# Experts, further blocks and combining of an MoE layer: three instruction blocks with barriers, written as one block with semaphores

## The chip, the cores and the metric

One Trainium2 chip, one of its NeuronCores. The metric is the device time of one execution in microseconds (us), the median of several runs. The engines are named as in the profile: PE (TensorE matmul), PEld (TensorE weight load), DVE (VectorE), ACT (ScalarE), POOL (GpSimd), SP (SyncE). A q behind a name (ACTq, PEldq) marks an instruction of that engine's sequencer, such as a wait, a branch, a register operation or the issue of a DMA.

## What is computed

One step of a hybrid decoder layer for 1024 prompt tokens and 32 sample tokens (8 sequences of 4). The token mixer (gated DeltaNet and sliding-window attention) stands ahead of it and is not touched. Behind it comes the mixture of experts, cut here to what matters:

```python
def moe_ffn(h, ids, weights, w_gate, w_up, w_down):   # h: (1056, 1024), two experts per token
    ...   # rows sorted by expert, each expert's rows padded to blocks of MOE_BLOCK = 128
    def expert_block(args):
        xblk, e = args
        return (jax.nn.silu(xblk @ w_gate[e]) * (xblk @ w_up[e])) @ w_down[e]
    yb = lax.map(expert_block, (xb, block_e)).reshape(P, D)
    y = jnp.zeros((N + 1, D), h.dtype).at[slot_tok].add(yb * slot_w[:, None])
    return y[:N]
...
    f = moe_ffn(hf, ids, weights, w_gate, w_up, w_down).reshape(B, T, D)
    x = x + gt2 * rmsnorm(f, g_ffn_post)
```

There are 32 experts with EXPERT_FF = 512 and D_MODEL = 1024, all in float32.

## The kernel before

The last part of the program, `channel_mixer` (L2929), calls three functions one after the other. Each opens a block of its own, and between two blocks all five engines meet at a barrier: every engine drains and signals, POOL collects the signals and releases all. So no engine begins the next block before the slowest has ended this one.

**Experts** (`experts`, L2456 to L2713). 33 rounds: the first block of 128 rows of each of the 32 experts, and one round (`over`) for the first further block of an expert that has more than 128 rows. In a round SP loads six units of 1 MB of weights (L2508), POOL gathers 128 token rows from HBM by index (L2540), ACT and DVE split weights and activations into a rounded high part and a rest (L2611, L2669), PE multiplies in three products (L2566, L2577), ACT copies the result out of PSUM (L2631) and stores it to the scratch `expert_out_scratch` in HBM (L2633). At the end ACT waits until its last two stores have landed. The tiles are two sets of six weight units, four tiles `ex_wh` for the high parts, and smaller ones.

**Further blocks** (`overflow_experts`, L2716 to L2831). Up to 15 more blocks for experts that are longer still. Each engine loads their number, `more`, from the tile `over` into a register (L2738, a TENSOR_LOAD), loops five times (L2739), and in each pass branches over a body of three blocks if there are no such blocks (L2740):

```python
            more = eng.value_load(c.over[0:1, NOV:NOV + 1], min_val=0, max_val=NOV - 1)
            with eng.Fori(0, (NOV - 1) // GROUP) as i:
                with eng.If(i * GROUP < more):
                    for m in range(GROUP):
```

SP also issues here, ahead of its loop, two loads for combining: `cb_gate` (L2749) and `cb_gpost` (L2750), 512 KB each. ACT writes one element of `ov_th` (L2812) ahead of its loop. L2745 is the barrier at the end of this block.

**Combining** (`combine`, L2834 to L2926). Nine tiles of tokens, `t` = 0 to 8, the last of 32 rows. For each, POOL gathers the two expert rows of each token from `expert_out_scratch` (L2872; four pairs of buffers `cb_y1`, `cb_y2`), ACT scales the first by its weight (`first`, L2881), DVE adds the weighted second into `cb_f` (`joined`, L2906), ACT forms the root of the mean square (`root`, L2886 to L2890), DVE scales and adds the residual (`out`, L2914, L2916), and SP stores the tile (L2861). SP first issues eight small loads of the sample tokens' gate (L2857). DVE first multiplies `cb_gate` by `cb_gpost` (L2918). ACT loads an activation table first (L2876). The order of each engine is as written: ACT does `first(0)`, `first(1)`, then `root(0)`; DVE does `joined(0)`, `joined(1)`, then `out(0)`.

Of the kernel before, what the change touches and what calls it, by code (L numbers as in the profile page):

```python
# [6 lines left out]
ALU = mybir.AluOpType  # L7
# [2448 lines left out]
def experts(nc, c, w_gate, w_up, w_down):  # L2456


    with ExitStack() as ctx:
# [8 lines left out]
        xh, xl = (k.sb(f"ex_{n}", [P, D], F32R) for n in ("xh", "xl"))  # L2468
        th, two, gu = (k.sb("ex_" + n, [P, FF]) for n in ("th", "two", "gu"))
        ah, al = (k.sb("ex_" + n, [P, FF], F32R) for n in ("ah", "al"))  # L2470
# [5 lines left out]
            "used", "w_high", "w_low", "idx", "turned", "x_high", "x_low", "tanhed", "two", "prod", "aturned", "a_high", "a_low", "y_copied"))  # L2476

# [26 lines left out]
        with nc.Block() as block:  # L2504
            @block.sync
            def _(sp):
# [23 lines left out]
                downs(NR - 2, 1, over)  # L2530

            @block.gpsimd
            def _(pool):
# [14 lines left out]
                gather(NR - 1, 0)  # L2548

            @block.tensor  # L2550
            def _(pe):
# [51 lines left out]
                downs(NR - 1, 0)  # L2603

            @block.scalar
            def _(act):
# [107 lines left out]


def overflow_experts(nc, c, g_post, w_gate, w_up, w_down):  # L2716


    with ExitStack() as ctx:
        k = Kit(nc, ctx)  # L2720
        wg, wu = k.sb("ov_wg", [P, KD, FF]), k.sb("ov_wu", [P, KD, FF])
        wd = k.sb("ov_wd", [P, FF // P, D])
        idx = k.sb("ov_idx", [P, 1], U32)
        seen = k.sb("ov_seen", [1, 1])
        x, xT, y = (k.sb("ov_" + n, [P, D]) for n in ("x", "xT", "y"))
        th, two, gu, actT = (k.sb("ov_" + n, [P, FF]) for n in ("th", "two", "gu", "actT"))
        TT = [k.psum(f"ov_T{b}") for b in range(2)]
        pg, pu, pa = k.psum("ov_gate"), k.psum("ov_up"), k.psum("ov_aT")
        pd = k.psum("ov_down", (P, D))
        w_loaded, x_loaded, stored, idxs, turned, t_act, t_dve, ups, tanhed, twos, prods, aturned, a_out, downed, y_act, y_dve = (k.sem("ov_" + n) for n in (  # L2730
            "w_loaded", "x_loaded", "stored", "idx", "turned", "t_act", "t_dve", "up", "tanhed", "two", "prod", "aturned", "a_out", "downed", "y_act", "y_dve"))

        GROUP = 3
        assert (NOV - 1) % GROUP == 0

        def blocks(eng, body, done=None):

            more = eng.value_load(c.over[0:1, NOV:NOV + 1], min_val=0, max_val=NOV - 1)  # L2738
            with eng.Fori(0, (NOV - 1) // GROUP) as i:  # L2739
                with eng.If(i * GROUP < more):  # L2740
                    for m in range(GROUP):
                        body(i * GROUP + m, eng.value_load(c.over[0:1, bass.ds(i * GROUP + (m + 1), 1)], min_val=0, max_val=NE - 1))
                    if done:
                        done(i)
        with nc.Block() as block:  # L2745
            @block.sync
            def _(sp):
                at = slice(5 * D, 6 * D)
                sp.dma_start(c.gate[:, 0, :], c.mod[0:1, at].to_broadcast([P, D])).then_inc(c.gate_loaded, 16)  # L2749
                sp.dma_start(c.gpost[:], g_post[0:1, :].to_broadcast([P, D])).then_inc(c.gate_loaded, 16)  # L2750

                def body(n, e):
                    sp.wait_ge(downed, n)
                    sp.dma_start(wg[:], pmajor(w_gate[0, bass.ds(e, 1)].rearrange("a k n -> (a k) n"))).then_inc(w_loaded, 16)
                    sp.dma_start(wu[:], pmajor(w_up[0, bass.ds(e, 1)].rearrange("a k n -> (a k) n"))).then_inc(w_loaded, 16)
                    sp.dma_start(wd[:], kmajor(w_down[0, bass.ds(e, 1)].rearrange("a k n -> (a k) n"))).then_inc(w_loaded, 16)
                blocks(sp, body)

            @block.gpsimd
            def _(pool):  # L2760
                def body(n, e):
                    pool.wait_ge(turned, n)
                    nc.gpsimd.tensor_copy(idx[:], c.ids[:, bass.ds(n + (NE + 1), 1)]).then_inc(idxs, 1)
                    pool.wait_ge(idxs, n + 1)
                    nc.gpsimd.tensor_tensor(seen[:], c.bias[0:1, 0:1], c.bias[0:1, 0:1], ALU.add)
                    pool.indirect_dma_start(x[:], None, c.h2[:], bass.IndirectOffsetOnAxis(ap=idx[:, 0:1], axis=0)).then_inc(x_loaded, 16)
                blocks(pool, body)

            @block.tensor
            def _(pe):  # L2770
                def body(n_, e):
                    pe.wait_ge(x_loaded, n_ * 16 + 16)
                    for n in range(KD):
                        last = nc.tensor.transpose(TT[n // 4][:, (n % 4) * P:(n % 4 + 1) * P], x[:, n * P:(n + 1) * P], c.ident[:])
                    last.then_inc(turned, 1)
                    pe.wait_ge(t_act, n_ + 1)
                    pe.wait_ge(t_dve, n_ + 1)
                    pe.wait_ge(w_loaded, n_ * 48 + 48)
                    for w, dst in ((wg, pg), (wu, pu)):
                        for n in range(KD):  # L2780
                            last = nc.tensor.matmul(dst[:], xT[:, n * P:(n + 1) * P], w[:, n, :], start=(n == 0), stop=(n == KD - 1))
                    last.then_inc(ups, 1)
                    pe.wait_ge(prods, n_ + 1)
                    for n in range(FF // P):
                        last = nc.tensor.transpose(pa[:, n * P:(n + 1) * P], gu[:, n * P:(n + 1) * P], c.ident[:])
                    last.then_inc(aturned, 1)
                    pe.wait_ge(a_out, n_ + 1)
                    pe.wait_ge(y_act, n_)
                    pe.wait_ge(y_dve, n_)
                    for h in range(2):  # L2790
                        for n in range(FF // P):
                            last = nc.tensor.matmul(pd[:, h * 512:(h + 1) * 512], actT[:, n * P:(n + 1) * P], wd[:, n, h * 512:(h + 1) * 512],
                                                    start=(n == 0), stop=(n == FF // P - 1))
                    last.then_inc(downed, 1)
                blocks(pe, body)

            @block.scalar
            def _(act):
                def body(n, e):
                    act.wait_ge(turned, n + 1)  # L2800
                    nc.scalar.activation(xT[:, 0:512], TT[0][:], ACT.Copy).then_inc(t_act, 1)
                    act.wait_ge(ups, n + 1)
                    nc.scalar.activation(th[:], pg[:], ACT.Tanh, scale=0.5).then_inc(tanhed, 1)
                    act.wait_ge(aturned, n + 1)
                    nc.scalar.activation(actT[:], pa[:], ACT.Copy).then_inc(a_out, 1)
                    act.wait_ge(downed, n + 1)
                    act.wait_ge(stored, n * 16 + 16)
                    nc.scalar.activation(y[:, 0:512], pd[:, 0:512], ACT.Copy).then_inc(y_act, 1)
                    act.wait_ge(y_act, n + 1)
                    act.wait_ge(y_dve, n + 1)  # L2810
                    act.dma_start(c.yb[bass.ds(n * P + (NE + 1) * P, P), :], y[:]).then_inc(stored, 16)
                nc.scalar.activation(th[0:1, 0:1], c.bias[0:1, 0:1], ACT.Copy).then_inc(stored, 16)  # L2812

                def done(i):
                    act.wait_ge(stored, i * (16 * GROUP) + (16 * GROUP + 16))
                    nc.scalar.activation(th[0:1, 0:1], c.bias[0:1, 0:1], ACT.Copy)
                blocks(act, body, done)

            @block.vector
            def _(dve):  # L2820
                def body(n, e):
                    dve.wait_ge(turned, n + 1)
                    nc.vector.tensor_copy(xT[:, 512:D], TT[1][:]).then_inc(t_dve, 1)
                    dve.wait_ge(tanhed, n + 1)
# [4 lines left out]
                    dve.wait_ge(stored, n * 16 + 16)  # L2829
                    nc.vector.tensor_copy(y[:, 512:D], pd[:, 512:D]).then_inc(y_dve, 1)  # L2830
                blocks(dve, body)  # L2831


def combine(nc, c, y_prompt, y_sample):  # L2834

# [252 lines left out]
```

## Time and profile before

| what | us |
|---|---|
| runs (three) | 2506.07, 2507.3, 2510.52 |
| median of the runs | 2507.3 |
| span of the profiled execution, first to last instruction | 2501.4 |

The profile gives the profiled execution by its span alone; the median of the runs is 5.9 us above that span, which is what lies around it (start and end of the launch, and the scatter between executions). All times inside the profile are counted from the span's start. The page gives busy time by engine, the views of stretches (windows) give it for a piece of the span, the timeline gives single instructions, and the view of one source line gives also the sequencers' instructions, with their shortest, median and longest duration and the times of the first and the last.

### The profile page before, as it was taken

What the parts mean: (1) busy time and instruction counts of PE and PEld (TensorE: products, weight loads), DVE (VectorE), ACT (ScalarE), POOL (GpSimd) and SP (SyncE); (2) the same over time, 40 slices, a digit from 0 to 9 for tenths busy, and PEclk for the clock granted to TensorE, in tenths of its full rate; (3) what the DMA queues carried; (4) which work ended last, traced back from release to release, by engine and by line L of the source; (5) the groups of instructions that cost most, each with busy time, mean ns of one, the idle gap of its engine ahead of it and who ended that gap; (6) DMA issues with size and microseconds to landing.
All of it is one profiled execution on the core that took longest, in us unless ns stands there. A gap on an engine that the chain in (4) does not pass through costs nothing. (4 is left out here: it accounts for less than half of the span.)

```text
span 2501.4 us, 35761 instructions
## 1 busy us (share of the span) xinstructions
PE 2212.4 (88%) x13104; PEld 1942.0 (78%) x13105; DVE 1528.1 (61%) x2035; ACT 1143.0 (46%) x1623; POOL 378.2 (15%) x388
## 2 busy tenths in 40 slices
PE   6789999999997699999699999879489999999990
PEld 3578888988986598788599999868368888888870
DVE  3455675666566422566544444355669898989975
ACT  3343244344333311444434343233167777777764
POOL 1020220220221223223200000020021111111103
PEclk8899999999999876999899999989689999999995
DMA  9511121021021315400345555463569999999956
GB/s 382 169 46 39 32 71 52 20 70 52 24 66 27 98 39 153 150 18 4 118 139 149 149 147 152 117 204 110 202 248 406 404 403 401 409 399 406 405 195 236
DMA packets 310883, 432.17 MB, mean 173 GB/s; under 512 B 57698, under 2 KB 251730, under 8 KB 290755
## 3 DMA queue, kind: packets, MB, share of 16 engines
q1 hardware_dynamic: 289788, 369.53, 42.6%
q0 software_dynamic: 11296, 39.46, 4.2%
q10 hardware_dynamic: 9720, 22.11, 2.3%
q8 instruction: 51, 0.84, 0.1%
q14 instruction: 28, 0.23, 0.0%
HBM read 375.98 MB, written 57.10 MB: 173 GB/s over the span
## 5 line engine op out<-in xcount | busy, mean ns | idle before, releaser
L2669 DVE TENSOR_TENSOR ex_w_r<-ex_w,ex_wh 128x2048 fp32r<-128x2048 f32 x198 | 446.8, 2284 | 61.5 <-ACT ex_wh L2611 61.3
L2611 ACT ACTIVATE ex_wh<-ex_w 128x2048 fp32r<-128x2048 f32 x198 | 379.2, 1917 | 120.2 <-PE ex_up L2566 40.3
L2039 DVE TENSOR_TENSOR mg_w_r<-mg_w,mg_wh 128x1024 fp32r<-128x1024 f32 x94 | 115.0, 1225 | 134.4 <-ACT mg_wh L2001 134.3
L2001 ACT ACTIVATE mg_wh<-mg_w 128x1024 fp32r<-128x1024 f32 x94 | 99.6, 1059 | 174.3 <-DVE mg_out L2064 87.5
L908 PE MATMUL gd_ps<-hh,gd_wh 128*128 128x352 f32 x368 | 122.9, 334 | 10.7 <-ACT preS L628 10.7
L1988 PE MATMUL mg_psum<-hh,mg_wh 128*128 128x352 f32 x384 | 125.2, 326 | 1.7 <-PEq L1752 1.7
L1988 PE MATMUL mg_psum<-hh,mg_w_r 128*128 128x352 f32 x384 | 124.7, 325 | 0.0
L1988 PE MATMUL mg_psum<-hT_r,mg_wh 128*128 128x352 f32 x384 | 124.3, 324 | 0.0
L1988 PE MATMUL mg_psum<-mg_xh,mg_wh 128*128 128x352 f32 x384 | 124.0, 323 | 0.1
L1988 PE MATMUL mg_psum<-mg_xh,mg_w_r 128*128 128x352 f32 x384 | 123.6, 322 | 0.0
L908 PE MATMUL gd_ps<-hh,gd_w_r 128*128 128x352 f32 x368 | 118.3, 322 | 0.0
L908 PE MATMUL gd_ps<-hT_r,gd_wh 128*128 128x352 f32 x368 | 118.0, 321 | 0.0
L2537 POOL COPY ex_idx<-slot_tokens 128x1 uint32 (+1 forms) x33 | 39.0, 1183 | 498.3 <-PE ex_T L2556 461.1
L2566 PE MATMUL ex_gate<-ex_wh,ex_xh 128*128 128x512 f32 x264 | 108.1, 410 | 4.4 <-DVE ex_xl L2678 4.4
L2577 PE MATMUL ex_down<-ex_wh,ex_ah 128*128 128x512 f32 x264 | 108.0, 409 | 2.4 <-DVE ex_al L2682 2.4
L2566 PE MATMUL ex_gate<-ex_w_r,ex_xh 128*128 128x512 f32 x264 | 105.3, 399 | 0.0
L2566 PE MATMUL ex_gate<-ex_wh,ex_xl 128*128 128x512 f32 x264 | 105.3, 399 | 0.0
L2577 PE MATMUL ex_down<-ex_w_r,ex_ah 128*128 128x512 f32 x264 | 105.3, 399 | 0.0
L2577 PE MATMUL ex_down<-ex_wh,ex_al 128*128 128x512 f32 x264 | 105.2, 398 | 0.0
L767 DVE SCALAR_TENSOR_TENSOR gd_y<-gd_pre,gd_tw,gd_y 128x1024 f32<-128x1024 f32 x72 | 104.1, 1446 | 1.6
L2566 PE MATMUL ex_up<-ex_wh,ex_xl 128*128 128x512 f32 x264 | 104.8, 397 | 0.0
L2566 PE MATMUL ex_up<-ex_w_r,ex_xh 128*128 128x512 f32 x264 | 104.6, 396 | 0.0
(634 smaller groups left out, 5970.7 us busy)
## 6 DMA issues: line engine op xcount, KB each, us to landing
ex_w<-in_w_gate_dram SPq DMA_DIRECT2D x66, 1024.0 KB, 8.0
ex_w<-in_w_up_dram SPq DMA_DIRECT2D x66, 1024.0 KB, 7.5
ex_w<-in_w_down_dram SPq DMA_DIRECT2D x66, 1024.0 KB, 8.4
ada_w<-in_w_ada_dram SPq DMA_DIRECT2D x24, 1024.0 KB, 15.9
mg_w<-in_w_in_dram SPq DMA_DIRECT2D x48, 512.0 KB, 3.7
expert_out_scratch<-ex_y ACTq DMA_DIRECT2D x33, 512.0 KB, 7.7
gd_w<-in_w_in_dram SPq DMA_DIRECT2D x32, 512.0 KB, 4.5
mg_w<-in_w_br_gdn_dram SPq DMA_DIRECT2D x24, 512.0 KB, 3.7
```

The source lines that it names most:

```text
L767: nc.vector.scalar_tensor_tensor(y[t][:], pre[:, t, a:a + T], tw[:, t, a:a + 1], y[t][:], ALU.mult, ALU.add).then_inc(out, 1)
L908: last = nc.tensor.matmul(dst, a, b, start=(n == 0 and v == 0), stop=(n == KD - 1 and v == 2))
L1988: last = nc.tensor.matmul(pm[b][q][:, 0:R], a, x, start=(m == 0 and v == 0), stop=(m == KD - 1 and v == 2))
L2001: nc.scalar.activation(wh[q][:], wl[q][:], ACT.Copy).then_inc(w_high, 1)
L2039: nc.vector.tensor_tensor(wl_r[q][:], wl[q][:], wh[q][:].bitcast(F32), ALU.subtract).then_inc(w_low, 1)
L2537: nc.gpsimd.tensor_copy(idx[b][:], c.ids[:, bass.ds(e, 1)]).then_inc(idxs, 1)
L2566: last = nc.tensor.matmul(dst, a, w, start=(v == 0 and m == 0 and first == 0), stop=(v == 2 and m == 3 and first == 4))
L2577: last = nc.tensor.matmul(pd[:, n * FF:(n + 1) * FF], a, w[:, 2 * m + n, :], start=(half == 0 and m == 0 and v == 0), stop=(half == 1 and ...
L2611: nc.scalar.activation(wh[at][:], wl[b][u][:], ACT.Copy).then_inc(w_high, 1)
L2669: nc.vector.tensor_tensor(wl_r[b][u][:], wl[b][u][:], wh[at][:].bitcast(F32), ALU.subtract).then_inc(w_low, 1)
```

## The change

`overflow_experts` and `combine` are gone as functions; what their engines did stands now in `experts`, behind what each engine does there, in one block. There is one barrier at its end in place of three.

- **Tiles.** The tiles of the further blocks and of combining lie over those of the experts (`late`, from the start of the first weight unit to `late_end`, behind `ex_al`). For that, `ex_xh`, `ex_xl`, `ex_th`, `ex_two`, `ex_gu`, `ex_ah`, `ex_al` are allocated ahead of `ex_idx`, `ex_x`, `ex_y`. The further blocks use the experts' PSUM tiles.
- **SP** waits until the last store of each of the two expert buffers has landed (`LAST`), then issues the loads of `cb_gate` and `cb_gpost`, runs through its loop of further blocks, issues the eight small gate loads, and stores the output tiles as before.
- **POOL** runs through its loop behind its last gather of token rows; then it waits for the last stores (`LAST`) and for a new semaphore `v_done`, and gathers for combining.
- **PE** waits for ACT's last copy out of PSUM (`copied`), then runs through its loop.
- **ACT** loads `more` ahead of its last copy and store, writes the one element of `ov_th` behind the store's issue, runs through its loop, writes one element of a new tile `ov_seal`, which signals `v_done`, loads the table and combines. It no longer waits for its last stores.
- **DVE** runs through its loop behind its last work for the experts, and combines.

The diff, cut; the bodies of further blocks and of combining are those of before under new names, but where shown:

```diff
-def experts(nc, c, w_gate, w_up, w_down):
+def experts(nc, c, g_post, w_gate, w_up, w_down, y_prompt, y_sample):
...
+        xh, xl = (k.sb(f"ex_{n}", [P, D], F32R) for n in ("xh", "xl"))
+        th, two, gu = (k.sb("ex_" + n, [P, FF]) for n in ("th", "two", "gu"))
+        ah, al = (k.sb("ex_" + n, [P, FF], F32R) for n in ("ah", "al"))
+        c.late_end = nc.sbuf_base
...
+        LAST = ((0, 16 * (NE // 2 + 1)), (1, 16 * (NE // 2)))
+        at = [c.late]
+
+        def late(name, shape, dt=F32):
+
+            where = at[0]
+            size = 4
+            for n in shape[1:]:
+                size *= n
+            at[0] += -(-size // 32) * 32
+            return nc.alloc_sbuf_tensor_at(name, shape, dt, offset=where)
+        wg, wu = late("ov_wg", [P, KD, FF]), late("ov_wu", [P, KD, FF])
+        wd = late("ov_wd", [P, FF // P, D])
+        vidx, vseen, vseal = late("ov_idx", [P, 1], U32), late("ov_seen", [1, 1]), late("ov_seal", [1, 1])
+        vx, vxT, vy = (late("ov_" + n, [P, D]) for n in ("x", "xT", "y"))
+        vth, vtwo, vgu, actT = (late("ov_" + n, [P, FF]) for n in ("th", "two", "gu", "actT"))
...
+        def further(eng):
+
+            return eng.value_load(c.over[0:1, NOV:NOV + 1], min_val=0, max_val=NOV - 1)
+
+        def blocks(eng, more, body, done=None):
+
+            with eng.Fori(0, (NOV - 1) // GROUP) as i:
+                with eng.If(i * GROUP < more):
+                    for m in range(GROUP):
+                        body(i * GROUP + m, eng.value_load(c.over[0:1, bass.ds(i * GROUP + (m + 1), 1)], min_val=0, max_val=NE - 1))
+                    if done:
+                        done(i)
+        WAYS = 4
...
+        gate, gpost = late("cb_gate", [P, 2, D]), late("cb_gpost", [P, D])
+        y1, y2 = ([late(f"cb_{n}{b}", [P, D]) for b in range(WAYS)] for n in ("y1", "y2"))
+        f = [late(f"cb_f{b}", [P, D]) for b in range(2)]
+        junk = late("cb_junk", [P, D])
+        o = [late(f"cb_o{b}", [P, D]) for b in range(WAYS)]
+        ss, lg, rs = (late("cb_" + n, [P, N9]) for n in ("ss", "lg", "rs"))
+        assert at[0] <= c.late_end, at[0]
...
+                for b, n in LAST:
+                    sp.wait_ge(stored[b], n)
+                at = slice(5 * D, 6 * D)
+                sp.dma_start(gate[:, 0, :], c.mod[0:1, at].to_broadcast([P, D])).then_inc(gate_loaded, 16)
+                sp.dma_start(gpost[:], g_post[0:1, :].to_broadcast([P, D])).then_inc(gate_loaded, 16)
...
+                blocks(sp, further(sp), further_block)
+                for b in range(NB):
+                    sp.dma_start(gate[b * TS:(b + 1) * TS, 1, :], c.mod[1 + b:2 + b, 5 * D:6 * D].to_broadcast([TS, D])).then_inc(gate_s_loaded, 16)
+                for t in range(N9):
+                    sp.wait_ge(outs_, t + 1)
+                    dst = y_prompt[0, t * P:(t + 1) * P, :] if t < NT else y_sample.rearrange("b t d -> (b t) d")
+                    sp.dma_start(dst, o[t % WAYS][0:rows_of(t), :]).then_inc(out_stored[t % WAYS], 16)
...
+                    pool.wait_ge(copied, NR)
...
+                blocks(pool, further(pool), further_block)
+                for b, n in LAST:
+                    pool.wait_ge(stored[b], n)
+                pool.wait_ge(v_done, 1)
+                for t in range(N9):
+                    b, r = t % WAYS, rows_of(t)
+                    if t >= WAYS:
+                        pool.wait_ge(fs, t - WAYS + 1)
+                    for n, y_ in enumerate((y1, y2)):
...
+                pe.wait_ge(copied, NR)
...
+                blocks(pe, further(pe), further_block)
...
+                more = further(act)
                 store(NR - 1, 0, NE // 2, 6 * NR)
-                act.wait_ge(stored[0], 16 * (NE // 2 + 1))
-                act.wait_ge(stored[1], 16 * (NE // 2))
...
+                nc.scalar.activation(vth[0:1, 0:1], c.bias[0:1, 0:1], ACT.Copy).then_inc(v_stored, 16)
+
+                def done(i):
+                    act.wait_ge(v_stored, i * (16 * GROUP) + (16 * GROUP + 16))
+                    nc.scalar.activation(vth[0:1, 0:1], c.bias[0:1, 0:1], ACT.Copy)
+                blocks(act, more, further_block, done)
+                nc.scalar.activation(vseal[:], c.bias[0:1, 0:1], ACT.Copy).then_inc(v_done, 1)
+                nc.scalar.preload_act_table_set('natural_log_exp_and_others')
...
+                blocks(dve, further(dve), further_block)
...
+        c.late = -(-nc.sbuf_base // 32) * 32
...
-            experts(nc, c, w_gate, w_up, w_down)
-    c.gate, c.gpost = k.sb("cb_gate", [P, 2, D]), k.sb("cb_gpost", [P, D])
-    c.gate_loaded, c.gate_s_loaded = k.sem("cb_gate_loaded"), k.sem("cb_gate_s_loaded")
-    if upto >= 7:
-        overflow_experts(nc, c, g_ffn_post, w_gate, w_up, w_down)
-    if upto >= 8:
-        combine(nc, c, outs[0], outs[1])
+            experts(nc, c, g_ffn_post, w_gate, w_up, w_down, outs[0], outs[1])
```

ACT, from its last copy for the experts on. `ex_y` is the copy out of PSUM, `ov_th` and `ov_seal` are the writes of one element, the TENSOR_LOAD with its ISA rows is the load of `more`. Before:

```order
L2631 ACTIVATE ex_y<-ex_down 128x1024
L2633 DMA expert_out_scratch<-ex_y 128x1024
L2504 UNCONDITIONAL_BRANCH
L2797 UNCONDITIONAL_BRANCH
L2812 ACTIVATE ov_th<-bias 1x1
L2738 TENSOR_LOAD over
L2738 ISA x2
L2739 UNCONDITIONAL_BRANCH
L2739 ISA
L2740 COMPARE_AND_BRANCH
```

and in the change:

```order
L2503 TENSOR_LOAD over
L2503 ISA x2
L2752 ACTIVATE ex_y<-ex_down 128x1024
L2754 DMA expert_out_scratch<-ex_y 128x1024
L2798 ACTIVATE ov_th<-bias 1x1
L2507 UNCONDITIONAL_BRANCH
L2507 ISA
L2508 COMPARE_AND_BRANCH
```

The load of `more` moved ahead of the copy, and the two branches, L2504 into the barrier and L2797 out of it, are gone.

POOL, from the end of its loop of further blocks to the first gathers for combining, with the semaphores that an instruction waits for (they carry the name of their first owner in the program). Before:

```order
L2739 REGISTER_ALU
L2739 COMPARE_AND_BRANCH
L2745 UNCONDITIONAL_BRANCH
L2865 UNCONDITIONAL_BRANCH [waits barrier_Pool_Activation_PE_DVE_SP_gather]
L2872 DMA cb_y<-expert_out_scratch,slot 128x1024 x8
```

and in the change:

```order
L2507 REGISTER_ALU
L2507 COMPARE_AND_BRANCH
L2642 DMA cb_y_11065<-expert_out_scratch,slot 128x1024 [waits ds_s_loaded0,gd_w_loaded1,gd_w_loaded2]
L2642 DMA cb_y_11069<-expert_out_scratch,slot 128x1024
L2642 DMA cb_y_11066<-expert_out_scratch,slot 128x1024
```

In place of the barrier the first gather waits for three semaphores: `v_done` and the landings of the last stores in the two expert buffers. In the 33 rounds of experts themselves no engine's order differs.

## Rows read from the trace of the kernel before

**Rows 1.** The page, part 1: the span, and busy time by engine

```profile
span 2501.4 us, 35761 instructions
PE 2212.4 (88%) x13104; PEld 1942.0 (78%) x13105; DVE 1528.1 (61%) x2035; ACT 1143.0 (46%) x1623; POOL 378.2 (15%) x388
```

**Rows 2.** Stretches: one expert round, then four pieces of the end

```profile
core 0: us, PE busy (x) PEld busy (x) DVE busy (x) ACT busy (x) POOL busy (x), PEclk, DMA share, GB/s
2375.90:2393.94 18.04, 18.04 (x85) 14.66 (x84) 16.55 (x12) 14.38 (x11) 0.00 (x0) 1.00 0.99 402
...
2439.87:2442.59 2.72, 0.00 (x0) 0.00 (x0) 0.00 (x0) 0.01 (x1) 0.00 (x0) 1.00 0.47 193
2442.59:2453.01 10.42, 0.00 (x0) 0.00 (x0) 0.00 (x0) 0.20 (x1) 0.00 (x0) 0.51 0.26 105
2453.01:2464.58 11.57, 0.00 (x0) 0.00 (x0) 2.51 (x2) 2.43 (x2) 8.44 (x9) 0.50 0.71 231
2465.86:2499.04 33.18, 0.00 (x0) 0.00 (x0) 32.62 (x27) 21.88 (x43) 10.56 (x9) 0.50 0.74 295
```

**Rows 3.** Timeline of ACT, last copy of the experts to first tile of combining

```profile
2438.47 1.02 ACT L2631 ACTIVATE ex_y<-ex_down 128x1024 f32<-128x1024 f32 x1 [8.23 <-PE ex_down L2577]
2439.53 0.34 ACTq L2633 DMA_DIRECT2D expert_out_scratch<-ex_y  x1
2442.59 0.20 ACT L2812 ACTIVATE ov_th<-bias 1x1 f32<-1x1 f32 x1 [3.09 <-PEq L2504]
2453.01 1.28 ACT L2876 ACT_TABLE_LOAD   x1 [10.22 <-PEq L2745]
2460.70 1.15 ACT L2881 ACTIVATE cb_y<-cb_y,weight 128x1024 f32<-128x1024 f32 x1 [6.41 <-DMA cb_y<-expert_out_scratch,slot]
```

**Rows 4.** Source lines L2504, L2739, L2740, L2745: shortest/median/longest ns, first and last start

```profile
L2504 ACTq COMPARE_BRANCH  x1: 38/38/38, 2442.2 to 2442.2; - x1
...
L2739 ACTq MOVE  x1: 38/38/38, 2443.4 to 2443.4; - x1
...
L2740 ACTq COMPARE_BRANCH  x5: 50/50/50, 2443.5 to 2445.3; - x5
L2740 PEldq COMPARE_BRANCH  x5: 221/221/5658, 2443.7 to 2452.2; - x5
...
L2745 ACTq DRAIN  x1: 8/8/8, 2445.6 to 2445.6; - x1
L2745 DVEq DRAIN  x1: 19/19/19, 2446.3 to 2446.3; - x1
L2745 SPq DRAIN  x1: 7/7/7, 2446.5 to 2446.5; - x1
L2745 POOLq DRAIN  x1: 46/46/46, 2446.7 to 2446.7; - x1
L2745 PEldq DRAIN  x1: 13/13/13, 2452.8 to 2452.8; - x1
```

**Rows 5.** Timeline of POOL: the first gathers for combining, and a later one

```profile
2453.70 1.39 POOL L2872 DMA_INDIRECT cb_y<-expert_out_scratch,slot  x1 [81.82 <-PEq L2853]
...
2471.40 1.74 POOL L2872 DMA_INDIRECT cb_y<-expert_out_scratch,slot  x1 [1.80 <-DVE cb_f L2906]
```

**Rows 6.** Timeline of DVE: end of the experts, first and last tiles of combining

```profile
2430.27 0.69 DVE L2682 TENSOR_TENSOR ex_al<-ex_aT,ex_ah 128x512 fp32r<-128x512 f32 x1 [2.80 <-ACT ex_ah L2626]
...
2461.97 1.28 DVE L2906 SCALAR_TENSOR_TENSOR cb_f<-cb_y,weight 128x1024 f32<-128x1024 f32 x1 [7.69 <-ACT cb_y L2881]
2465.86 1.28 DVE L2906 SCALAR_TENSOR_TENSOR cb_f<-cb_y,weight 128x1024 f32<-128x1024 f32 x1 [2.61 <-ACT cb_y L2881]
...
2469.85 1.28 DVE L2906 SCALAR_TENSOR_TENSOR cb_f<-cb_y,weight 128x1024 f32<-128x1024 f32 x1
...
2497.83 1.21 DVE L2916 TENSOR_TENSOR cb_o<-cb_o,x 32x1024 f32<-32x1024 f32 x1
```

**Rows 7.** Timeline of SP: the gate loads

```profile
2442.94 0.43 SPq L2750 DMA_DIRECT2D cb_gpost<-in_g_ffn_post_dram  x1
2453.00 2.65 SPq L2857 DMA_DIRECT2D cb_gate<-mod_scratch  x8
```

**Rows 8.** Stretches of 2 us and one of 10, columns as in rows 2

```profile
2442.00:2444.00 2.00, 0.00 (x0) 0.00 (x0) 0.00 (x0) 0.20 (x1) 0.00 (x0) 0.69 0.07 27
2444.00:2446.00 2.00, 0.00 (x0) 0.00 (x0) 0.00 (x0) 0.00 (x0) 0.00 (x0) 0.50 0.72 289
2446.00:2448.00 2.00, 0.00 (x0) 0.00 (x0) 0.00 (x0) 0.00 (x0) 0.00 (x0) 0.50 0.55 221
2454.00:2456.00 2.00, 0.00 (x0) 0.00 (x0) 0.28 (x1) 0.29 (x1) 1.69 (x2) 0.50 0.21 57
2456.00:2458.00 2.00, 0.00 (x0) 0.00 (x0) 0.00 (x0) 0.00 (x0) 1.39 (x3) 0.50 0.85 283
...
2474.00:2484.00 10.00, 0.00 (x0) 0.00 (x0) 9.89 (x9) 7.13 (x14) 5.70 (x5) 0.50 1.01 395
```

**Rows 9.** DMA issues of 2442 to 2452 us: KB each, us to landing

```profile
cb_gpost<-in_g_ffn_post_dram SPq DMA_DIRECT2D x1, 512.0 KB, 4.9
```

More of the change, by code:

```diff
@@ new lines, in experts @@
+        WAYS = 4
+        N9 = NT + 1
+        gate, gpost = late("cb_gate", [P, 2, D]), late("cb_gpost", [P, D])
[5 more added lines that the diff above has]
+        assert at[0] <= c.late_end, at[0]
+        ready, gate_loaded, gate_s_loaded = (k.sem("cb_" + n) for n in ("gate_ready", "gate_loaded", "gate_s_loaded"))
@@ L2478, in rounds, with both_loaded, rows_of @@
+        out_stored = [k.sem(f"cb_stored{b}") for b in range(WAYS)]
+        loaded = [k.sem(f"cb_loaded{b}") for b in range(WAYS)]
+        firsts, fs = k.sem("cb_first"), k.sem("cb_f")
+        def both_loaded(t):
+            return 32 * (t // WAYS + 1)
+        squared, logged, rooted, scaled, outs_ = (k.sem("cb_" + n) for n in ("squared", "logged", "rooted", "scaled", "out"))
+        def rows_of(t):
+            return P if t < NT else NS
         def rounds(eng, body):
@@ new lines, in first, with root @@
+                def first(t):
+                    b, r = t % WAYS, rows_of(t)
+                    act.wait_ge(loaded[b], both_loaded(t))
+                    nc.scalar.activation(y1[b][0:r, :], y1[b][0:r, :], ACT.Copy, scale=c.weight[0:r, t, 0:1]).then_inc(firsts, 1)
+                def root(t):
+                    r = rows_of(t)
+                    act.wait_ge(fs, t + 1)
+                    nc.scalar.activation(junk[0:r, :], f[t % 2][0:r, :], ACT.Square, accum_out=ss[0:r, t:t + 1]).then_inc(squared, 1)
+                    act.wait_ge(squared, t + 1)
+                    nc.scalar.activation(lg[0:r, t:t + 1], ss[0:r, t:t + 1], ACT.Ln, scale=1.0 / D, bias=c.bias[0:r, 0:1]).then_inc(logged, 1)
+                    act.wait_ge(logged, t + 1)
+                    nc.scalar.activation(rs[0:r, t:t + 1], lg[0:r, t:t + 1], ACT.Exp, scale=-0.5).then_inc(rooted, 1)
@@ L2665, in _ @@
+                for t in range(2):
+                    first(t)
+                for t in range(N9):
+                    root(t)
+                    if t + 2 < N9:
+                        first(t + 2)
             @block.vector
@@ L2713, in _ @@
                 a_rest(NR - 1)
[L2716 to L2824, printed above, removed]
-                    nc.vector.scalar_tensor_tensor(two[:], th[:], 1.0, pg[:], ALU.add, ALU.mult).then_inc(twos, 1)
-                    dve.wait_ge(twos, n + 1)
-                    nc.vector.tensor_tensor(gu[:], two[:], pu[:], ALU.mult).then_inc(prods, 1)
-                    dve.wait_ge(downed, n + 1)
-                    dve.wait_ge(stored, n * 16 + 16)
-                    nc.vector.tensor_copy(y[:, 512:D], pd[:, 512:D]).then_inc(y_dve, 1)
-                blocks(dve, body)
```

133 lines of the change are left out of this document (69 added, 64 removed).

## Prediction

> **What bounds the kernel now.** I read the page first, for the span of the profiled execution, 2501.4 us [rows 1]. PE leads with 88% of it, but the change touches nothing in the stages where PE works, so the average says little; the views of stretches say where a gain could lie. In an expert round PE is busy for all of 18.04 us and the DMA engines at 0.99 [rows 2]: that stage is full, and its order is kept. Then comes an empty part. Between 2439.87 us, where ACT has issued its last store of an expert's result, and the first gather for combining at 2453.70 [rows 3, 5], no engine does work that anybody needs, but for the store's flight. From then on 7.0 us pass until tile 0 is there (2460.70) [rows 3], and 12.16 until DVE starts on tile 1 (2465.86) [rows 6]. From 2465.86 to the last DVE instruction DVE is busy 32.62 of 33.18 us [rows 2]: combining is bound by DVE once two tiles have arrived. It ends at 2499.04, and the last output's store makes the rest up to 2501.4.
>
> So the end of this kernel is a chain: last store, barrier, block of further blocks, barrier, gathers, DVE. Nothing in DVE's 33 us changes. What counts is when the first gather is issued, and how fast the first two tiles then arrive.
>
> The middle block does nothing here but loop: behind the write of `ov_th` there is no busy row of it. Its length is that of its slowest engine. The view of its lines shows the drains at its end [rows 4]: ACT at 2445.6, DVE 2446.3, SP 2446.5, POOL 2446.7, and PE at 2452.8. PE's first branch over the bodies took 5658 ns, its median one 221; ACT's took 50 each [rows 4]. So 6 us of this block are PE's alone, and PE has no part in combining.
>
> **The change, part by part.**
>
> 1. *The first barrier and ACT's wait for its stores.* ACT saw its last store landed at 2442.2 [rows 4]; the barrier added 0.4 until 2442.59, where `ov_th` is written [rows 3]. The wait for the landing does not go away, it moves to POOL and SP, but ACT now loops while the store is in flight.
>
> 2. *ACT's loop, which gates `v_done`.* The load of `more` took from 2442.59 to 2443.4 [rows 3, 4], 0.8 us. It now stands ahead of the last copy, in the 8.23 us in which ACT waits for PE [rows 3], and costs nothing; without that cover it would cost the 0.8. The loop took from the MOVE at 2443.4 to the drain at 2445.6 [rows 4], 2.2 us. It starts now at 2439.87 + about 0.05, ends at 2442.1, and the write of `ov_seal` takes as long as that of `ov_th`, 0.20 us [rows 3], with 0.05 to start it: `v_done` at about 2442.35. The store has landed by 2442.2, so `v_done` comes last by 0.15 us, practically together.
>
> 3. *POOL.* Its own part of the block lasted from 2442.6 to 2446.7 [rows 4]; it now lies behind POOL's last gather of token rows, well ahead of the end, since POOL has been idle for 81.82 us when the first gather for combining comes [rows 5]. A gather that waits for another engine starts 0.27 us behind it: 2471.40 behind the `cb_f` that ended at 2469.85 + 1.28 = 2471.13 [rows 5, 6]. So the first gather goes out at 2442.35 + 0.27 = 2442.6 in place of 2453.7: **11.1 us earlier**. Queued behind this wait on POOL are only the other gathers.
>
> 4. *The second barrier and PE.* PE loops after its last matmul, which ends where ACT's copy begins (2438.47), and after that copy, so from 2439.5 [rows 3]. Its part of the block was 2442.6 to 2452.8 [rows 4], 10.2 us; it will last until about 2450. Nobody waits for it before the end of the program at 2491, so nothing. DVE ends its expert work at 2430.96 [rows 6] and has 10 us and more for 3 us of loop: nothing. The table load of 1.28 us [rows 3] now comes at 2442.4, inside the 7 us that the first gathers fly: nothing.
>
> 5. *Gate loads.* `cb_gate` and `cb_gpost` go out at 2442.2 and 2442.6, 0.35 us earlier than before; the second landed 4.9 us after its issue [rows 9]. Before, they had the DMA engines for themselves: shares 0.07, 0.72 and 0.55 over three stretches of 2 us make 2.7 us of all 16 engines [rows 8]. Now the gathers come on top. Data of a gather flows about 2 us after its issue at 2453.70 (the share is 0.21 in the stretch from 2454 and 0.85 in the next [rows 8]), so now from 2444.6; some 0.7 of the 2.7 us are done by then, and 2.0 are left to share. Below, the cost is nothing: the first gathers move only 283 GB/s at a share of 0.85, while gathers and output stores together reach 395 [rows 8], so a second stream may fill gaps. Above, it is the whole 2.0 us. The gathers leave about a tenth of 9 us idle, which takes up half; I take **+1.0 us**. The Trainium skill's "DMA: Bandwidth & Descriptors", section "Queues, rings and completion order", says that each DMA engine takes turns between the queues it has work for. By that rule the gathers get every other turn until the loads are through, the whole 2.0 us count, and the gain would be 9.1.
>  The product of `cb_gate` and `cb_gpost` stands ahead of `joined(0)` on DVE. With landing at 2442.6 + 4.9 and at most 2.0 more, and 1.2 us for the product (DVE's time for such a tile [rows 6]), it is ready by 2450.7; `joined(1)`, which matters, would start at 2465.86 - 10.1 = 2455.8. Room enough.
>
> 6. *The eight small gate loads* were issued at 2453.00, just ahead of the gathers' data [rows 7]; now behind SP's loop of 3 us, at 2446.3 or so. They are 0.13 MB, 0.3 us of the DMA engines at most, and needed only by the last tile: nothing.
>
> 7. *Tiles.* POOL and DVE now write over weights and high parts, but only after the last store landed, when all of these are dead. No new wait comes of it.
>
> Sum: -11.1 + 1.0 = **-10.1 us**; the span goes from 2501.4 to 2491.3. The median of the runs stands 5.9 above the span, so 2507.3 - 10.1 = **2497.2 us**. A measurement of this kernel can tell some 0.2% from no change, 5.0 us; the three runs lie 4.5 us apart.
>
> **The rivals.**
>
> *A stalled branch on ACT.* PE's first branch over the bodies took 5.66 us [rows 4]. ACT's loop stands at another place of its program now, and the same could happen there. For it speaks that PE's case is real; against it, that ACT's bodies are short (its five branches took 50 ns each) and the program around them has lost only two branches. Then `v_done` comes at 2448.0, the gather at 2448.2, 5.5 us earlier than before; the gate loads are through by then and cost nothing: 2501.8. The Trainium skill, "Runtime: NRT & Kernel Launch", section "Instruction fetch mechanics", says that a taken branch to a target outside the pages at hand must wait for a fetch, and that this window is larger for PE. The trace agrees on the stall and not on who has it: it was PE's.
>
> *The rounds grow.* `ex_xh`, `ex_xl`, `ex_ah`, `ex_al`, the products and `ex_x`, `ex_y` change their addresses. If an address made DVE's or ACT's instructions longer, a round would hold until DVE is the bound: it is busy 16.55 of 18.04 us [rows 2], so that the first 1.5 us, 9%, cost nothing. 0.5 us beyond that in each of 33 rounds make +16.5, and with -10.1 the time would be 2513.7. This decides from 0.3 us a round on. Nothing in the trace shows a dependence on addresses; but the profile cannot exclude it.
>
> *The gap was not removable.* Something that I take for hidden is still waited for, a PE that holds the block, or gathers that return late whenever they start, since four of them fly before DVE begins. For this speaks only that the landing, and not an engine, ends ACT's 6.41 us wait [rows 3]. Then the gain shrinks to what the first barrier gave, 0.4 us: 2506.9.
>
> **How the numbers follow.** Forecast 0.83. Stalled branch 0.07: by 5.5 us it lies at the edge of what can be told. Not removable 0.06. Rounds grow 0.04. The forecast's own bounds are -11.1 and -9.1, with a loop on ACT that may take 1 us more; to that comes the scatter of medians of three, 1 to 3 us. So low is 2507.3 - 11.1 - 2.7 = 2493.5, and high 2503.0, which takes in the stalled branch. Faster: 0.83 and nearly half of the 0.07, less a scatter that hides it now and then: 0.85. Slower: 0.04. Same: the remaining 0.11.
>
> **What would show it.** In the profile of the changed kernel: the first gather at 2442.6 (0.4 either way), behind the write of `ov_seal`; ACT's write of `ov_th` right behind its last store's issue; the branch of 5.6 us still on PE, with nobody behind it; the DMA share above 0.9 between 2445 and 2448; DVE's first `cb_f` around 2451.5 and its second around 2455.8; DVE's stretch of 33.2 us kept; the expert rounds at 18.04. I am wrong in part 2 if the gather comes more than 1 us later than 2442.6, in part 5 if the second `cb_f` starts more than 2 us off 13.2 us behind the first gather, and wrong altogether if rounds or anything ahead of 2438 us moved.

## The result

The changed kernel ran in 2489.97 us (median of 4 runs, 2480.9 to 2493.57) against 2507.44 (4 runs): the ratio is 0.9917, with an interval of 0.989 to 0.9944, or 17.5 us less. Timed again beside one another it was 2486.17 against 2506.79, ratio 0.9917 (0.9904 to 0.9931). The forecast of 2497.2 with 2493.5 to 2503.0 was too small a gain; its direction was right.

Two things changed in the profile, and I had foreseen one. First the expected one, the end: the time from the start of ACT's last copy of an expert's result to the end of the span. Timelines of the changed kernel, from ACT's last copy on (start us, length us, then engine, line, operation; q is a sequencer):

```profile
2431.36 1.02 ACT L2752 ACTIVATE ex_y<-ex_down 128x1024 f32<-128x1024 f32 x1 [8.17 <-PE ex_down L2671]
2432.41 0.34 ACTq L2754 DMA_DIRECT2D expert_out_scratch<-ex_y  x1
2432.80 0.20 ACT L2798 ACTIVATE ov_th<-bias 1x1 f32<-1x1 f32 x1 [0.42 <-ACT ex_y L2752]
2435.06 0.20 ACT L2804 ACTIVATE ov_seal<-bias 1x1 f32<-1x1 f32 x1 [2.06 <-issue]
2445.41 1.15 ACT L2810 ACTIVATE cb_y<-cb_y,weight 128x1024 f32<-128x1024 f32 x1 [8.85 <-DMA cb_y<-expert_out_scratch,slot]
```

```profile
2436.10 0.94 POOL L2642 DMA_INDIRECT cb_y<-expert_out_scratch,slot  x1 [69.30 <-ACT ov_seal L2804]
```

```profile
2446.67 1.28 DVE L2895 SCALAR_TENSOR_TENSOR cb_f<-cb_y,weight,cb_y 128x1024 f32<-128x1024 f32 x1 [3.56 <-ACT cb_y L2810]
2450.56 1.28 DVE L2895 SCALAR_TENSOR_TENSOR cb_f<-cb_y,weight,cb_y 128x1024 f32<-128x1024 f32 x1 [2.61 <-ACT cb_y L2810]
```

Counted from the start of ACT's last copy: the first gather goes out at 4.74 us (before 15.23 [rows 3, 5]), DVE's second `cb_f` starts 14.46 us behind it (12.16 [rows 5, 6]), and the rest to the end of the span is 35.5 us as before. The end lasts 54.7 us in place of 62.9: **8.2 us less** between these two profiles.

The second thing stands in the rounds of the experts, which I had called full. ACT's copies of two successive rounds, before and after:

```profile
2356.34 1.03 ACT L2631 ACTIVATE ex_y<-ex_down 128x1024 f32<-128x1024 f32 x1 [0.89 <-PE ex_down L2577]
2374.52 1.03 ACT L2631 ACTIVATE ex_y<-ex_down 128x1024 f32<-128x1024 f32 x1 [0.89 <-PE ex_down L2577]
```

```profile
2351.26 1.03 ACT L2752 ACTIVATE ex_y<-ex_down 128x1024 f32<-128x1024 f32 x1 [0.81 <-PE ex_down L2671]
2368.96 1.03 ACT L2752 ACTIVATE ex_y<-ex_down 128x1024 f32<-128x1024 f32 x1 [0.81 <-PE ex_down L2671]
```

A round took 18.18 us and takes 17.70, the first thirty from copy to copy alike to 0.01 us; the last two are shorter in both. From the first copy to the last it is 573.0 against 558.0 us, and 0.7 more ahead of the first: **15.7 us less**. Over these two rounds the stretches read (core 0: us, busy time of PE, PEld, DVE, ACT, POOL, then clock, DMA share, GB/s), before and after:

```profile
2356.34:2374.52 18.18, 18.18 (x86) 14.78 (x85) 15.89 (x12) 14.25 (x11) 2.72 (x3) 1.00 1.01 402
```

```profile
2351.26:2368.96 17.70, 17.70 (x86) 14.73 (x85) 15.89 (x11) 14.26 (x12) 3.06 (x3) 1.00 1.01 411
```

PE reads as busy without a gap in both, and the DMA share as 1.01 in both, though the engines moved 402 GB/s and then 411: neither reading tells that a round could be shorter. The matmuls' timeline shows where it became so, before and after:

```profile
2108.15 0.40 PE L2566 MATMUL ex_up<-ex_wh,ex_xl 128*128 128x512 f32 x1
2108.38 0.40 PE L2566 MATMUL ex_up<-ex_wh,ex_xh 128*128 128x512 f32 x1
2108.62 0.39 PE L2566 MATMUL ex_up<-ex_w_r,ex_xh 128*128 128x512 f32 x1
2108.85 0.40 PE L2566 MATMUL ex_up<-ex_wh,ex_xl 128*128 128x512 f32 x1
```

```profile
2109.61 0.39 PE L2660 MATMUL ex_up<-ex_wh,ex_xl 128*128 128x512 f32 x1
2109.84 0.39 PE L2660 MATMUL ex_up<-ex_wh,ex_xh 128*128 128x512 f32 x1
2110.07 0.39 PE L2660 MATMUL ex_up<-ex_w_r,ex_xh 128*128 128x512 f32 x1
2110.30 0.39 PE L2660 MATMUL ex_up<-ex_wh,ex_xl 128*128 128x512 f32 x1
```

From start to start it is 234 ns before and 227 after (medians over all rounds), with the clock granted in full in both; the 0.48 us of a round are 6.7 ns for each of its 72 matmuls. The two parts make 23.9 us; the span fell by 15.3, because the program ahead of the experts, which the change does not touch, took 8.6 us longer in this execution (the first expert instruction at 1829.9 us, before at 1821.3).

So the theories. **A**: the rounds are shorter because of where tiles stand in SBUF; the change allocates `ex_xh`, `ex_xl`, `ex_ah`, `ex_al` (the stationary operands of the matmuls, the 128 x 128 pieces that PE holds while the weights stream past) ahead of the 96 bytes of `ex_idx` and `ex_seen`. **B**: rounds differ between executions or chips, whatever the kernel. For the end: **C**, the gate loads cost the first gathers 2.3 us; **D**, what held the second barrier was PE's long branch.

### The profile page after: what moved, and what is told of

Its sections match the earlier page's. It is cut to its first block and busy times, and to the rows that moved or that the text cites. A ratio compares the mean times of both kernels' runs of the same rounds, so it can differ in the third digit from the quotient of the medians.

```text
span 2486.1 us, 35740 instructions
## 1 busy us (share of the span) xinstructions
PE 2202.7 (89%) x13104; PEld 1946.3 (78%) x13105; DVE 1528.2 (61%) x2035; ACT 1144.1 (46%) x1624; POOL 387.7 (16%) x388
## 5 line engine op out<-in xcount | busy, mean ns | idle before, releaser
L2613 POOL COPY ex_idx<-slot_tokens 128x1 uint32 (+1 forms) x33 | 48.9, 1482 | 474.8 <-PE ex_T L2650 437.6
L625 ACT ACTIVATE gd_pre<-gd_ps 128x352 f32<-128x352 f32 (+1 forms) x47 | 21.3, 453 | 177.5 <-PE gd_ps L908 170.6
```

Source lines behind the costliest of these rows:

```text
L2613: nc.gpsimd.tensor_copy(idx[b][:], c.ids[:, bass.ds(e, 1)]).then_inc(idxs, 1)
```

## The experiments

The addresses below are those of the built programs, in bytes within a partition. All weight tiles (`ex_w`, `ex_wh`) begin at the same place modulo 2048; "distance" is how far the stationary tiles are off that place, modulo 2048: 96 in the kernel before (`ex_xh` at 208640), 0 in the change (192160).

**before_again**: no edit.

> The kernel before, unchanged, to see what one execution's profile gives a second time. Theory A (the expert rounds of the changed kernel are shorter because tiles stand at other addresses): expert rounds of 18.18 us again, and the part from ACT's last copy of an expert's result to the end 62.9 us. Theory B (rounds differ from execution to execution or chip to chip, whatever the kernel): another period, perhaps 17.7 us. Time: same as before within 0.2%.

2505.22 against 2507.87, ratio 0.999 (0.9978 to 1.0003); rounds of 18.18 us. The end took 61.7 us, so single profiles of the end differ by about 1 us. Over all runs of this case it took 61.7 to 62.9 us in the four profiles with three barriers, 62.3 on average, and 54.1 to 55.6 in the nine that have the changed end as it is, 54.7 on average. The change is thus worth **7.5 us** there, and the 8.2 of the first pair are somewhat flattering.

**order_alone**, the kernel before with only this part of the change:

```diff
+        xh, xl = (k.sb(f"ex_{n}", [P, D], F32R) for n in ("xh", "xl"))
+        th, two, gu = (k.sb("ex_" + n, [P, FF]) for n in ("th", "two", "gu"))
+        ah, al = (k.sb("ex_" + n, [P, FF], F32R) for n in ("ah", "al"))
         idx = [k.sb(f"ex_idx{b}", [P, 1], U32) for b in range(2)]
         seen = k.sb("ex_seen", [1, 1])
         x, y = ([k.sb(f"ex_{n}{b}", [P, D]) for b in range(2)] for n in ("x", "y"))
-        xh, xl = (k.sb(f"ex_{n}", [P, D], F32R) for n in ("xh", "xl"))
-        th, two, gu = (k.sb("ex_" + n, [P, FF]) for n in ("th", "two", "gu"))
-        ah, al = (k.sb("ex_" + n, [P, FF], F32R) for n in ("ah", "al"))
```

> The kernel before with one part of the change: ex_xh to ex_al are allocated ahead of ex_idx, ex_x, ex_y. Three blocks and barriers stay. Theory A: rounds of 17.70 us in place of 18.18, 33 x 0.48 = 15.8 us faster, end part still 62.9 us. Theory B (execution or chip): no change against the kernel before on the same chip, rounds as in before_again.

Ratio 0.9948 (0.9933 to 0.9963), 2494.83 against 2507.87, that is 13.0 us less with an interval of 9 to 17; rounds 17.70, end 62.0:

```profile
2336.47 1.03 ACT L2631 ACTIVATE ex_y<-ex_down 128x1024 f32<-128x1024 f32 x1 [0.81 <-PE ex_down L2577]
2354.17 1.03 ACT L2631 ACTIVATE ex_y<-ex_down 128x1024 f32<-128x1024 f32 x1 [0.81 <-PE ex_down L2577]
```

B falls: moving tiles, with nothing else of the change, gives the shorter rounds.

**phase_alone**, the kernel before with 32 bytes ahead of `ex_xh` (distance 128):

```diff
+        k.sb("ex_pad", [P, 8])
         xh, xl = (k.sb(f"ex_{n}", [P, D], F32R) for n in ("xh", "xl"))
```

> The kernel before with 32 bytes of padding ahead of ex_xh, so that ex_xh, ex_xl, ex_ah, ex_al begin at 32 bytes past a multiple of 64, as the weight tiles ex_w and ex_wh do and as in the change; they keep their place in the memory otherwise (208672 in place of 208640). Theory A1 (the offset within 64 bytes counts): rounds of 17.70 us, 15.8 us faster. Theory A2 (the place in the memory, or the neighbours, count): rounds stay at 18.18 us, no change. Theory B: no change.

Ratio 0.9992 (0.9975 to 1.001); rounds 18.08 us. The simple rule, the offset within 64 bytes, is refuted: `ex_xh` has the change's offset here and is slow.

**change_offset0**, the changed kernel with the same pad ahead of `ex_xh` (192192, distance 32) and a second ahead of `ex_idx`.

> The changed kernel with 32 bytes of padding ahead of ex_xh (at 192192, a multiple of 64) and 32 more ahead of ex_idx, so that ex_x and ex_y stay at multiples of 64. Theory A1 (offset within 64 bytes): rounds go back to 18.18 us, the end part keeps its 54.7 us, and the time is that of before less 8.2 us, about 2499. Theory A2 (place): rounds stay at 17.70 us and the time is that of the changed kernel, about 2490.

Ratio 0.996 (0.9948 to 0.9971), 2497.82 us; rounds 18.09, end 55.4:

```profile
2342.19 1.03 ACT L2754 ACTIVATE ex_y<-ex_down 128x1024 f32<-128x1024 f32 x1 [0.88 <-PE ex_down L2673]
2360.28 1.03 ACT L2754 ACTIVATE ex_y<-ex_down 128x1024 f32<-128x1024 f32 x1 [0.87 <-PE ex_down L2673]
```

This is also the change without most of the address gain: some 10 us, about what its end and the 3 us left in the rounds give. Alone it would speak for the rule of the offset within 64 bytes, which phase_alone refutes; what fits all of these kernels is the distance: 0 fast, 32, 96, 128 slow.

**all_shift**, the changed kernel with everything behind the constants 32 bytes further up:

```diff
     c.bias = k.sb("bias", [P, 5])
+    k.sb("pad", [P, 8])
```

> The changed kernel with every tile behind the constants moved up by 32 bytes (a pad behind the tile bias): the weight tiles ex_w and ex_wh, the stationary tiles ex_xh, ex_xl, ex_ah, ex_al, and the tiles of the mixer. Theory A3 (what counts is the distance between the stationary tiles of a matmul and its streamed tiles, which stays 0 modulo 2048 bytes): rounds stay at 17.70 us and the whole time stays that of the changed kernel within 0.2%. Theory A4 (the absolute offset of each tile within 64 bytes counts): rounds and the mixer's stages get another length, a mixer matmul of 352 columns another spacing than 160 ns. End part 54.7 us in both.

Ratio 0.9897 (0.986 to 0.9934); rounds 17.70 and 17.73 in turn; the mixer's matmuls 160 ns apart as before. `ex_xh` stands at 192192 here, the very address at which change_offset0 was slow. So it is the distance to the streamed tiles, not the address alone.

**xy_moved**, the changed kernel with 64 bytes ahead of `ex_idx` only (`[P, 16]`).

> The changed kernel with 64 bytes of padding ahead of ex_idx, which puts ex_idx, ex_x, ex_y exactly where change_offset0 had them, while ex_xh to ex_al stay as in the change. Theory A (the stationary tiles' addresses set the rounds): 17.70 us. Rival (the rows that are gathered and stored, ex_x and ex_y, set them): 18.09 us, as in change_offset0.

Ratio 0.9922 (0.9898 to 0.9946); rounds of 17.73 us. Rows gathered and stored have no part in it; the 0.03 us stand in every second round of all_shift too.

**ah_moved**, the changed kernel with 32 bytes ahead of `ex_ah` only; one run.

> The changed kernel with 32 bytes of padding ahead of ex_ah only, so ex_ah and ex_al, the stationary tiles of the down products, stand 32 bytes off a multiple of 2048 from the weight tiles, and ex_xh, ex_xl stay at a multiple. Theory A3 (a matmul is slow when its own stationary tile is off): matmuls into ex_down about 5 us per 1000 longer each (232 ns from start to start), those into ex_gate and ex_up 227 ns; rounds 17.70 + 24 x 0.0055 = 17.83 us. Rival (one tile's address decides for the whole round, or the writers DVE and ACT are disturbed): all matmuls alike, 227 or 232 ns.

Rounds of 17.82 us, where 17.83 was expected. Within one round the matmuls of the down product are slow and those of the up product fast:

```profile
2095.67 0.40 PE L2672 MATMUL ex_down<-ex_w_r,ex_ah 128*128 128x512 f32 x1
2095.90 0.40 PE L2672 MATMUL ex_down<-ex_wh,ex_al 128*128 128x512 f32 x1
...
2098.00 0.40 PE L2672 MATMUL ex_down<-ex_wh,ex_al 128*128 128x512 f32 x1
...
2106.00 0.39 PE L2661 MATMUL ex_up<-ex_wh,ex_xl 128*128 128x512 f32 x1
...
2108.27 0.39 PE L2661 MATMUL ex_up<-ex_wh,ex_xh 128*128 128x512 f32 x1
```

From 2095.67 to 2098.00 are ten matmuls, start to start 233 ns; from 2106.00 to 2108.27 ten again, 227. The slowed matmuls are those whose stationary tiles are off, and no others. In such a row the tile for the next matmul, which PEld loads meanwhile, is off as well, so this run does not tell whether a matmul's own tile counts or the next one's.

**delta64, delta256, delta480**, the changed kernel with 64, 256 or 480 bytes ahead of `ex_xh`; one run each.

> The changed kernel with 64 bytes of padding ahead of ex_xh: the stationary tiles stand 64 bytes off a multiple of 2048 from the weight tiles. If only the distance modulo 64 counts: rounds of 17.70 us. If the distance counts modulo more (distances 32, 96 and 128 gave 18.09, 18.18 and 18.08 us): 18.1 us again.

> The same with 256 bytes. The slices of the stationary tiles lie 512 bytes apart and were all alike, so a period must divide 512. If it divides 256 as well: 17.70 us. If not: 18.1 us.

> The same with 480 bytes, 32 below the next multiple of 512. If small distances to either side are alike: 18.09 us as with 32. If a distance can also help: below 17.70 us, down to the 213 ns x 72 matmuls + transposes, where the loads of weights would bound the round instead (7.3 MB at the 411 to 420 GB/s that the DMA engines reach, 17.5 us).

All kernels together, with 96 and 128 from the kernel before:

| distance | 0 | 32 | 64 | 96 | 128 | 256 | 480 |
|---|---|---|---|---|---|---|---|
| round, us | 17.70 | 18.09 | 18.11 | 18.18 | 18.08 | 17.70 | 18.11 |

The two multiples of 256 are fast, the others tried are slow, by 0.38 to 0.48 us; none beat 17.70. The tiles behind `ex_xh` moved along in these kernels. Of them `ex_ah` and `ex_al` count by themselves (ah_moved), `ex_idx`, `ex_x` and `ex_y` do not (xy_moved), and the products `ex_th`, `ex_two`, `ex_gu` were not moved alone.

**gates_early**, the changed kernel with the gate loads ahead of SP's wait for the last stores:

```diff
-                for b, n in LAST:
-                    sp.wait_ge(stored[b], n)
+                sp.wait_ge(used, last_down(NR - 2, 0) + 1)
                 at = slice(5 * D, 6 * D)
...
+                for b, n in LAST:
+                    sp.wait_ge(stored[b], n)
```

> The changed kernel, but SP loads cb_gate and cb_gpost as soon as PE has used the weight tiles that lie under them (half of the second-last round's down product), some 13 us before the last store is issued, in a stretch where the DMA engines have nothing to load. Theory C (these 1 MB delay the first gathers by 2.3 us): DVE starts on tile 1 12.2 us or less behind the first gather in place of 14.5, the end part falls from 54.7 to 52.4 us, time 2.3 us below the changed kernel. Rival (the gathers themselves are slower after a direct start, or the eight small gate loads in their midst are at fault): 14.5 us again and no gain.

The end took 52.2 us; 2484.68 against 2506.24, ratio 0.9904 (0.9872 to 0.9937). POOL's first gather and DVE's second `cb_f`:

```profile
2429.45 0.94 POOL L2643 DMA_INDIRECT cb_y<-expert_out_scratch,slot  x1 [69.22 <-ACT ov_seal L2805]
```

```profile
2441.37 1.29 DVE L2896 SCALAR_TENSOR_TENSOR cb_f<-cb_y,weight,cb_y 128x1024 f32<-128x1024 f32 x1 [1.93 <-ACT cb_y L2811]
```

11.9 us apart, in place of 14.5, and the end 2.5 us shorter: C holds. The eight small loads still lie among the gathers, and show no cost of their own.

**pool_waits_pe**, the changed kernel, POOL held until PE is through its loop:

```diff
                 blocks(pe, further(pe), further_block)
+                nc.tensor.transpose(TT[0][:, 0:P], c.ident[:], c.ident[:]).then_inc(pe_done, 1)
...
                 pool.wait_ge(v_done, 1)
+                pool.wait_ge(pe_done, 1)
```

> The changed kernel, but POOL's first gather also waits for PE's end of its loop over further blocks (one added transpose of 128 columns on PE signals it). In the changed kernel PE ends that loop 9.25 us behind the start of ACT's last copy and the gather goes out at 4.74. Theory D (PE's long branch was what the barrier waited for, and freeing the gather of it is most of the end's gain): first gather at about 9.5 to 10.1 us, but the gate loads are through by then, so the end part is 54.7 + 5.1 - 2.3 = 57.5 us. Rival (the gain came from the barriers' own cost): first gather within 1 us of 4.74, end part within 1 us of 54.7.

The last copy starts at 2427.83; the gather:

```profile
2438.35 0.94 POOL L2644 DMA_INDIRECT cb_y<-expert_out_scratch,slot  x1 [75.08 <-PE ex_T L2727]
```

It goes out at 10.52 us instead of 4.74, 0.4 later than expected, and the end takes 56.95, 2.2 us more, not 5.8: with the gates through, tile 1 comes 10.9 us behind the gather. D holds for the gather: 5.8 of the 10.5 us won there come of not waiting for PE. The other 4.7 come of PE's being through its loop sooner. Of them 3.1 are its first branch starting 2.12 us behind the start of the last copy instead of 5.24, since it no longer waits for the last store, the barrier and the load of `more` behind it. Another 1.9 are that branch itself, which took 3.74 us here and 5.66 in the kernel before; the added transpose and smaller differences take 0.3 back.

**change_again, gates_early_again**: no edit to either, five rounds on one chip.

> The changed kernel, unchanged, timed again beside before on one chip. By the parts seen in the profiles (31 rounds shorter by 0.48 us and the last two by 0.6 together, some 15 us, and an end shorter by 7.2 to 8.2) the median should be 22 to 23 us below before, about 2485. Rival (something else in the program pays 5 us back, since four runs gave 17.5): the medians stay 17 to 18 us apart, and the profile shows the part ahead of the experts longer than 1821 to 1834 us, where it has lain for every kernel so far.

> The changed kernel with cb_gate and cb_gpost loaded early, timed again beside the changed kernel on one chip: 2.5 us below it, end part 52.2 us, the first tiles of combining as in gates_early (second cb_f 11.9 us behind the first gather). With 5 rounds the two medians may still overlap, since single runs lie up to 10 us apart.

Change: 2486.17 against 2506.79, 20.6 us less, interval 17 to 24; the expected 22 to 23 lie inside it. The parts give 15.7 and, with the averaged end, 7.5, together 23.2. Over the sixteen profiles the experts began at 1821.3 to 1834.3 us, on average at 1828.5 in the four kernels with three barriers and at 1828.4 in the twelve with one block. So the stages ahead pay nothing back that these profiles show, and they scatter by more than the missing 2 to 3 us. Gates early: 2482.78, ratio to before 0.9911 (0.9896 to 0.9926); end 52.25 against 54.13, 1.9 us less. By its profile it beats both kernels; its intervals and the changed kernel's overlap, so in time this is likely and not shown.

## Why the prediction was wrong

- **What bounds the kernel now**: "that stage is full, and its order is kept". This step failed. PE was busy without a gap and the DMA share stood at 0.99, as [rows 2] say, and I took that for a fixed length. But a matmul of 512 columns took 234 ns from start to start and could take 227, and the DMA engines could move 411 GB/s in place of 402. The row that I used also covers only a piece of a round, of 18.18 us. Of the signs that I named, "wrong altogether if rounds or anything ahead of 2438 us moved" is the one that came.
- **Part 7, tiles**, asked only for new waits and put nothing into the sum for the new addresses. This is the term that was missing. The rival on addresses had one direction alone. Rounds did change with the addresses of tiles that it names, but they became shorter, and on PE, where it had DVE or ACT longer: -15.7 us in the profile. I had given it 4%, as a loss. Without this term the change would have given what change_offset0 gave, about 10 us, and its 2497.82 us lie beside the forecast of 2497.2; there the end gave 6.9 (62.3 less 55.4), and the rounds still held some 3 us of the address gain, so the agreement with the 10.1 of the sum is luck.
- **Part 2**, ACT's loop: right. `ov_seal` is written 3.90 us behind the start of the last copy; forecast 3.88 (2442.35 less 2438.47).
- **Part 3**, POOL: short by 0.6. I took 0.27 us from the end of the awaited instruction to the gather, from a gather in the middle of a busy row. After 69 idle us it took 0.84 (2435.26 to 2436.10), and in pool_waits_pe 0.83 behind the end of PE's transpose; in the kernel before, the block ended with PE's drain at 2452.8 and the gather went out 0.9 behind it, the barrier included [rows 4, 5].
- **Part 4**, PE: right that nobody waits for it. Its branch was shorter this time:

```profile
L2508 PEldq COMPARE_BRANCH  x5: 221/221/3738, 2433.5 to 2440.1; - x5
...
L2560 PEldq DRAIN  x1: 13/13/13, 2440.6 to 2440.6; - x1
```

  3.7 us against 5.7 [rows 4], for the same jump in the source; it took 5.5 to 5.7 in the four profiles with three barriers and 3.6 to 3.9 in the twelve with one block. Why is open. The rival of a stalled branch on ACT did not come: its five branches took 50 ns each again.
- **Part 5**, gate loads: +1.0 forecast, +2.3 measured in the first pair. Between the changed kernel and gates_early it is 2.5, and 1.9 when both were run again. The scatter is wide: the second `cb_f` stands 11.1 to 12.2 us behind the first gather in the four profiles with three barriers, and 13.9 to 15.3 in the nine with the changed end, on average 2.9 more. The share of the DMA engines stood at 1.01 to 1.02 once the gathers' data flowed, so hardly any idle time was there to fill, and for 4 us they moved only 315 to 320 GB/s, less than the 395 that I had assumed for two streams:

```profile
2436.00:2438.00 2.00, 0.00 (x0) 0.00 (x0) 0.00 (x0) 0.56 (x1) 1.59 (x2) 0.50 0.83 252
2438.00:2440.00 2.00, 0.00 (x0) 0.00 (x0) 0.00 (x0) 0.00 (x0) 1.39 (x3) 0.50 1.02 315
2440.00:2442.00 2.00, 0.00 (x0) 0.00 (x0) 0.12 (x1) 0.00 (x0) 1.68 (x2) 0.50 1.01 320
```

  The upper bound, the gates' whole remaining work of 2.0 us, was nearer. The Trainium skill's rule of turns between queues ("DMA: Bandwidth & Descriptors", "Queues, rings and completion order"), by which 2.0 us count, agrees with the runs within their scatter: 1.9, 2.3 and 2.5 us in pairs of profiles, 2.9 by the averages. The product on DVE did not matter, as forecast.
- **Part 6**, small gate loads: no cost seen. **Sum**: the end gave 8.2 us where 10.1 were forecast, 0.6 lost in part 3 and 1.3 in part 5; by the averages it gave 7.5. The rounds gave 15.7 us more, and the range reached only 3.7 us below the forecast, so it could not hold them: the measured 2489.97 lie 7.2 below the forecast. The slower stages ahead hid the rest in the profile (-23.9 + 8.6 = -15.3, which is what the span shows).

## What to carry to other kernels

An engine that is busy without a gap need not have reached its limit: look at the time from start to start of its instructions, and compare it between stages. When a change moves allocations, list the addresses of every operand pair on the bounding engine before and after, and give the move a price with both signs; small tiles between large ones (here 96 bytes of indices) shift all that follow. When a barrier goes, ask what starts together with the work that it held back: here 1 MB of loads that had been alone.

## What the runs showed of the hardware

- A float32r matmul with 128 x 128 stationary and 512 streamed columns, in a dense row of such at the full granted clock, took 227 ns from start to start where the stationary tile's address differed from that of the streamed tile by a multiple of 256 bytes (distances 0 and 256), and 232 to 234 ns on average at distances 32, 64, 96, 128 and 480. It is the distance that counts (all_shift), and only the matmuls whose tiles are off are slow (ah_moved). Where DVE was idle from the start of one matmul to the end of the next, the spacing was the same (227.3 ns on average over 139 pairs in the change, 233.9 over 187 before), which speaks against a disturbance by DVE. That the load of the next stationary tile and the stream meet in one memory is a guess; no run shows it. Distances between 128 and 256 and between 256 and 480 were not tried, nor other shapes.
- The first indirect gather for combining started 0.83 us behind the signal in the change, after 69 idle us of POOL, and as much in pool_waits_pe after 75; later ones, after up to 2 idle us, 0.26. The long idle time is not shown to be the cause, since this gather is also the first behind POOL's loop.
- To jump over the same body the first time cost PE 5.5 to 5.7 us in the four profiles with three barriers and 3.6 to 3.9 in the twelve with one block, and 0.22 each later time. The same branch in the source took at most 0.07 us on ACT, POOL, SP and DVE. The cause is open.
